# Token statistics of an encoder layer on TensorE: squares as stationary operand, a column of ones moving

### Which function is being tuned?

```python
def rms_norm(x, g):
    xf = x.astype(jnp.float32)
    y = xf * lax.rsqrt(jnp.mean(xf * xf, axis=-1, keepdims=True) + EPS)
    return (y * g.astype(jnp.float32)).astype(x.dtype)

def reference(x, ...):                    # x: (1, 8192, 2048) float32
    h = rms_norm(x, norm_mix[l])          # one sum of 2048 squares per token
    proj = h @ w_in[l]                    # q 1024 | k 256 | v 256 | ...
    ...
    k = apply_axial_rope(rms_norm(k.reshape(B, S, N_KV_HEADS, HEAD_DIM), k_norm[l]), cos, sin)
    y_attn = self_attention(q, k, v) @ w_attn_o[l]
    ...                                   # gMLP branch, memory branch, gates, output, MLP
```

### Which lines change?

stat_burst now takes each 128x128 block of squares (channels by tokens) as the stationary operand and moves one column of ones, so that a token's sum accumulates on its own partition: 64 matmuls of one column in a tile instead of 32 of 256 columns. The copy of the sums and the float32 matmuls of stat_end go; the root reads PSUM directly, in banks 0 and 1 by turns. The row form of the last two tiles comes from four float32 matmuls of the root, broadcast along the free axis, with a float32 identity, and is copied rather than rooted. One small load brings that identity.

```diff
--- before.py
+++ after.py
@@ -128,7 +128,7 @@
     wsT = B(7, [512], BF16)
     kmT = B(8, [4, 256], BF16)
     vm = B(10, [2, 512], BF16)
-    eps_col, w32 = small[:, 0:1], small[:, 2:3]
+    eps_col = small[:, 0:1]
     g_mix = [gvec[:, c:c + 1] for c in range(16)]
     g_mem = [gvec[:, 16 + c:17 + c] for c in range(16)]
     g_ffn = [gvec[:, 32 + c:33 + c] for c in range(16)]
@@ -163,9 +163,8 @@
     epsq = [B(125.75, [4], F32), B(126, [4], F32)]
     tcol = B(127, [2, 64], F32)
     trow = [B(128, [2, 4, 64], F32), B(130, [2, 4, 64], F32)]
-    sd_bc = B(132, [512], F32)
     r_bc = [B(134, [512], F32), B(136, [512], F32)]
-    w32m = B(138, [128], F32)
+    identF = B(138, [128], F32)
     gsw = B(138.5, [128], F32)
     xs = [B(140 + 8 * i, [16, 256], BF16) for i in range(4)]
     wq_g = B(172, [16, 1024], BF16)
@@ -374,31 +373,27 @@
             i.then_inc(sg("kv_mm"), 1)
 
         def stat_burst(T, j):
-            o = 256 * (j // 2)
             if j == 2:
                 w.wait_ge(sg("sq_dve"), T + 1)
             else:
                 w.wait_ge(sg("sq_act"), 3 * T + (1, 2, 0, 3)[j])
             if j == 0:
-                w.wait_ge(sg("stat_cp"), T)
-            for k in range(8):
-                c = 8 * (j % 2) + k
-                jj = c % 4
-                i = pe.matmul(psum[32 * jj:32 * jj + 32, o:o + 256], lhsT=ones[:, 0:32], rhs=sqs[j % 2][:, k],
-                              start=(c < 4), stop=(c >= 12), tile_position=(0, 32 * jj))
+                w.wait_ge(sg("rt_sd"), T - 1)
+            for s2 in range(2):
+                o = 512 * (T % 2) + 2 * (j // 2) + s2
+                for k in range(8):
+                    i = pe.matmul(psum[:, o:o + 1], lhsT=sqs[j % 2][:, k, 128 * s2:128 * s2 + 128], rhs=ones[:, 0:1],
+                                  start=j == 0 and s2 == 0 and k == 0, stop=j % 2 == 1 and k == 7, skip_group_check=True)
             i.then_inc(sg("burst"), 1)
 
-        def stat_end(T):
-            w.wait_ge(sg("stat_cp"), T + 1)
-            w.wait_ge(sg("rt_sd"), T)
-            if T - 1 >= NT - 2:
-                w.wait_ge(sg("rbc_sd"), T - 1 - (NT - 2) + 1)
+        def stat_row(T):
+            w.wait_ge(sg("rt_sd"), T + 1)
+            w.wait_ge(sg("epsq"), T - (NT - 2) + 1)
+            w.wait_ge(sg("d_identF"), 16)
             for sub in range(4):
-                i = mm(psum[:, 512 + sub:513 + sub], sd_bc[:, sub * 128:(sub + 1) * 128], w32, True, True)
-            i.then_inc(sg("st4"), 1)
-            if T >= NT - 2:
-                w.wait_ge(sg("epsq"), T - (NT - 2) + 1)
-                mm(bank(1), w32m, sd_bc, True, True).then_inc(sg("stbc"), 1)
+                i = mm(psum[:, 512 * (T % 2) + sub * 128:512 * (T % 2) + (sub + 1) * 128],
+                       bc(sdt[T % 2][:, sub:sub + 1], [128, 128]), identF, True, True)
+            i.then_inc(sg("stbc"), 1)
 
         def k_tr(T):
             w.wait_ge(sg("krope"), T + 1)
@@ -410,7 +405,7 @@
                     i = tr(bank16(4 + T % 2)[:, j * 128:(j + 1) * 128], krope[T % 2][:, sub, h * 128:(h + 1) * 128])
             i.then_inc(sg("k_tr"), 1)
 
-        w.wait_ge(sg("const"), 4)
+        w.wait_ge(sg("const"), 2)
         for q in range(4):
             for hh in range(2):
                 w.wait_ge(sg(f"d_x{hh}{q}"), 16)
@@ -422,7 +417,6 @@
                             i.then_inc(sg("kv_mm"), 1)
         for j in range(4):
             stat_burst(0, j)
-        stat_end(0)
         for T in range(NT):
             nxt = T + 1 < NT
             if T > 0:
@@ -431,7 +425,8 @@
                 kv_mm(T, 1)
                 stat_burst(T, 3)
                 kv_mm(T, 2)
-                stat_end(T)
+                if T >= NT - 2:
+                    stat_row(T)
             if nxt:
                 stat_burst(T + 1, 0)
             if T > 0:
@@ -513,7 +508,7 @@
         q_tr(6)
         for g in range(1, NB):
             scores(g)
-        w.wait_ge(sg("const"), 6)
+        w.wait_ge(sg("const"), 4)
         ahead = NB
         for g in range(NG):
             if ahead <= g + NB and ahead < NG:
@@ -963,22 +958,17 @@
             w.wait_ge(sg("burst"), 4 * T + j - 1)
             ev(sqs[j % 2], xs[H % 4][:, 8 * (j % 2):8 * (j % 2) + 8], AF.Square).then_inc(sg("sq_act"), 1)
 
-        def stat_copy(T):
+        def stat_root(T):
             w.wait_ge(sg("burst"), 4 * T + 4)
-            w.wait_ge(sg("st4"), T)
-            if T - 1 >= NT - 2:
-                w.wait_ge(sg("stbc"), T - 1 - (NT - 2) + 1)
-            ev(sd_bc, bank(0), AF.Copy).then_inc(sg("stat_cp"), 1)
-
-        def stat_root(T):
-            w.wait_ge(sg("st4"), T + 1)
             w.wait_ge(sg("const"), 1)
-            ev(sdt[T % 2], psum[:, 512:516], AF.Sqrt, scale=1.0 / D, bias=eps_col).then_inc(sg("rt_sd"), 1)
+            ss = psum[:, 512 * (T % 2):512 * (T % 2) + 4]
+            ev(sdt[T % 2], ss, AF.Sqrt, scale=1.0 / D, bias=eps_col).then_inc(sg("rt_sd"), 1)
             if T >= NT - 2:
-                o = T - (NT - 2)
-                ev(epsq[o], psum[:, 512:516], AF.Copy, scale=EPS / D, bias=EPS * EPS).then_inc(sg("epsq"), 1)
-                w.wait_ge(sg("stbc"), o + 1)
-                ev(r_bc[o], bank(1), AF.Sqrt, scale=1.0 / D, bias=eps_col).then_inc(sg("rbc_sd"), 1)
+                ev(epsq[T - (NT - 2)], ss, AF.Copy, scale=EPS / D, bias=EPS * EPS).then_inc(sg("epsq"), 1)
+
+        def stat_bc(T):
+            w.wait_ge(sg("stbc"), T - (NT - 2) + 1)
+            ev(r_bc[T - (NT - 2)], bank(T % 2), AF.Copy).then_inc(sg("rbc_sd"), 1)
 
         def kv_evac(T, sub):
             r = rtok[T % 2][:, sub:sub + 1]
@@ -1002,7 +992,6 @@
         squares(0, 0)
         squares(0, 1)
         squares(0, 3)
-        stat_copy(0)
         stat_root(0)
         for T in range(NT):
             nxt = T + 1 < NT
@@ -1013,10 +1002,9 @@
                 k_sqrt(T - 1)
                 if nxt:
                     squares(T + 1, 0)
-                stat_copy(T)
+                stat_root(T)
                 if nxt:
                     squares(T + 1, 1)
-                stat_root(T)
             else:
                 squares(1, 0)
                 squares(1, 1)
@@ -1024,6 +1012,8 @@
             kv_evac(T, 1)
             k_sq_half(T, 0)
             kv_evac(T, 2)
+            if T >= NT - 2:
+                stat_bc(T)
             if T == 14:
                 w.wait_ge(sg("d_ktab"), 32)
                 for blk, of in ((0, 1), (1, 0), (2, 3), (3, 2)):
@@ -1226,9 +1216,7 @@
             w.wait_ge(step.sem, step.n)
 
         dve.memset(eps_col, EPS).then_inc(sg("const"), 1)
-        dve.memset(w32, 1.0 / 32.0).then_inc(sg("const"), 1)
         dve.memset(ones, 1.0).then_inc(sg("const"), 1)
-        dve.memset(w32m, 1.0 / 32.0).then_inc(sg("const"), 1)
         dve.memset(m_half, -0.5).then_inc(sg("const"), 1)
         dve.memset(V[:, :, 128:129], 1.0).then_inc(sg("const"), 1)
 
@@ -1341,7 +1329,6 @@
             b = tt % 2
             w.wait_ge(sg("q_sq"), tt + 1)
             if tt == 0:
-                w.wait_ge(sg("st4"), NT)
                 w.wait_ge(sg("stbc"), 2)
             dve.reduce_sum(out=q_ss[b], in_=heads(qsc[b][0]), axis=AX.X).then_inc(sg("q_ss"), 1)
             w.wait_ge(sg("q_sd"), tt + 1)
@@ -2034,6 +2021,7 @@
         load(gvec, gvec_d, sg("d_gvec"))
         for q in range(4):
             load(wkv_f[q], wkv_d[:, 4 * q:4 * q + 4, :], sg(f"d_wkv{q}"))
+        load(identF, ident_d, sg("d_identF"))
         load(tcol, tcol_d, sg("d_ktab"))
         load(grow, grow_d, sg("d_ktab"))
         t_load(0)
```

### What does the profiler show before the change?

How to read it: one execution, slowest core, us unless ns; L and a number is a source line. 1 busy time by engine, 2 the same in 40 slices (tenths; PEclk the granted TensorE clock), 3 DMA queues, 4 the chain that set the end, 5 groups by cost and what they waited for, 6 DMA issues and landing times.

```text
span 2273.7 us, 36619 instructions; the slowest of 8 cores (2268.8 to 2273.7 us)
## 1 busy us (share of the span) xinstructions
PE 2217.6 (98%) x14020; PEld 1141.1 (50%) x14020; DVE 1161.0 (51%) x1984; ACT 977.8 (43%) x1193; POOL 68.3 (3%) x127
## 2 busy tenths in 40 slices
PE   4999998999999999999999999999999999999999
PEld 1444444777777764544444444444444444444444
DVE  1656666111111115456666662466765765766576
ACT  2666646999999981411111111234014203302410
POOL 1000000000000002000000000000000000000000
PEclk8999999999999999999999999999999999999999
DMA  9999904200002112353543459353773684575575
GB/s 187 170 181 179 175 24 78 65 29 29 29 29 42 54 35 42 67 96 71 96 81 75 86 98 222 100 125 75 189 163 75 149 195 82 112 185 130 102 169 156
DMA packets 33769, 241.42 MB, mean 106 GB/s; under 512 B 3648, under 2 KB 3904, under 8 KB 16320
## 3 DMA queue, kind: packets, MB, share of 16 engines
q0 software_dynamic: 13968, 153.26, 37.9%
q1 hardware_dynamic: 19632, 85.82, 11.5%
HBM read 368.21 MB, written 24.12 MB: 173 GB/s over the span
## 4 chain that ended last, share of the span: by engine, by line
PE 77%; ACT 17%; DVE 2%; issue 2%; DMA 1%; POOL 0%; DVEq 0%; ACTq 0%; POOLq 0%
PE psum L885 32%; PE psum L361 31%; ACT arena L953 17%; PE psum L750 11%; DMA arena<-xT_all 1%; DVE arena L1222 1%; PE psum L505 1%; PE psum L387 1%; PE psum L364 1%; POOL arena L1924 0%; POOL arena L1941 0%; DVE arena L1370 0%; DVE arena L1454 0%; DVE arena L1346 0%; DVE arena L1490 0%
## 5 line engine op out<-in xcount | busy, mean ns | idle before, releaser
L361 PE MATMUL psum<-arena 128*128 128x512 bf16 (+3 forms) x4436 | 1001.2, 370 | 35.1 <-DMA arena<-xT_all 24.0
L953 ACT ACTIVATE arena<-psum 128x1536 bf16<-128x1536 f32 (+3 forms) x584 | 610.0, 1166 | 916.1 <-PE psum L885 496.5
L885 PE MATMUL psum<-arena 128*128 128x512 bf16 x3472 | 750.6, 379 | 1.7 <-DVE arena L1222 1.7
L1222 DVE TENSOR_TENSOR arena<-arena 128x1024 bf16<-128x1024 bf16 (+7 forms) x1071 | 624.8, 626 | 66.2 <-PE psum L361 18.6
L361 PEld LDWEIGHTS psum<-arena 128*128 128x128 bf16 (+1 forms) x4436 | 407.7, 101 | 447.3 <-issue 59.9
L885 PEld LDWEIGHTS psum<-arena 128*128 128x128 bf16 x3472 | 339.1, 98 | 413.1 <-issue 6.0
L1222 DVE TENSOR_TENSOR arena<-arena,psum 128x512 f32<-128x512 f32 x462 | 317.0, 687 | 396.3 <-PE psum L885 182.2
L953 ACT ACTIVATE arena<-arena 128x512 bf16<-128x512 f32 (+4 forms) x378 | 286.4, 767 | 274.6 <-DVE arena L1222 213.5
L505 PEld LDWEIGHTS psum<-arena 128*128 128x128 bf16 x4096 | 260.5, 97 | 82.5 <-issue 2.2
L505 PE MATMUL psum<-arena 128*128 128x129 bf16 x4096 | 289.5, 219 | 0.5 <-ACT arena L953 0.3
L750 PE MATMUL psum<-arena 128*128 128x512 bf16 x1176 | 261.0, 379 | 2.5 <-DVE arena L1222 2.5
(11 more groups left out here) (54 smaller groups left out, 215.1 us busy)
## 6 DMA issues: line engine op xcount, KB each, us to landing
arena<-wp POOLq DMA_DIRECT2D x16, 2048.0 KB, 14.8
arena<-wup POOLq DMA_DIRECT2D x16, 2048.0 KB, 15.0
arena<-wdn POOLq DMA_DIRECT2D x16, 2048.0 KB, 17.7
arena<-xT_all POOLq DMA_DIRECT2D x30, 1024.0 KB, 11.5
outT<-arena SPq DMA_DIRECT2D x14, 1024.0 KB, 9.0
arena<-outT SPq DMA_DIRECT2D x12, 1024.0 KB, 21.8
arena<-hsum_d SPq DMA_DIRECT2D x9, 1024.0 KB, 6.5
arena<-wq SPq DMA_DIRECT2D x16, 512.0 KB, 12.4
```

Of the source, the lines that this page charges most:

```text
L361: return pe.matmul(out, lhsT=lhsT, rhs=rhs, start=start, stop=stop)
L885: m = pe.matmul(bank(at), lhsT=a[:, k], rhs=b[:, k], start=start and k == ks[0], stop=k == 7, skip_group_check=True)
L953: return act.activation(out=out, in_=in_, func=func, **kw)
L1222: return dve.tensor_tensor(out=out, in0=in0, in1=in1, op=op)
```

### What were the times without the change?

| | |
|---|---|
| three runs, us | 2276.09 median, 2274.38 to 2446.94 |
| profiled execution | 2275.23 us, span of its slowest core 2273.7 us |
| spans of the 8 cores | 2268.8 to 2273.7 us |
| busy: PE, DVE, ACT | 98%, 51%, 43% of the span |
| 170 to 290 us: PE, DVE, ACT busy | 119.43, 76.50, 78.38 of 120 us |
| same stretch: granted TensorE clock, DMA engines busy | 1.00, 0.89 |
| matmuls of 512 columns at L885 | 3472, busy 750.6 us |
| L387 (stat_burst), 128x256 bf16, 32-column weights | 512, busy 26.8 us |
| L361, 128x1 float32 (stat_end) | 128 records, busy 16.1 us |
| L361, 128x512 float32 (stat_end, last two tiles) | 4 records, busy 2.2 us |
| ACT idle after L387, 50 to 320 us | 45.1 us, 28 times |

### What was predicted before the run?

TensorE was taken to bound the key/value stage: 12 us less from the tiles, perhaps 3 us from the start and last two tiles, 2 us taken back by loads, giving 2263 us, range 2255 to 2281 us.

### What happened to the run time?

Run time went down by 0.61%.

| | before | after |
|---|---|---|
| median of 10 runs, us | 2274.75 | 2260.52 |
| ratio to before, 95% interval | 1 | 0.9939, 0.9928 to 0.9949 |
| spans of the 8 cores in the profile, us | 2268.8 to 2273.7 | 2251.8 to 2256.9 |
| one regular tile of the key/value stage, us, all cores | 16.80 | 15.86, but for one tile of core 4 |

The account below looks back on a forecast made before the run.

Parts of the forecast that it names:

- TensorE bounds the stage and a gain there reaches the end whole: Key/value stage: TensorE, busy 119.43 of 120 us, sets the pace; its gain per tile counts 15 times.
- The float32 matmuls that redistributed the sums: stat_end, each key/value tile: these matmuls hold TensorE 0.79 us, which the change removes.
- A one-column matmul with weights of its own: New bursts, 64 per tile: 23 to 30 ns each in rows of 16, priced from the memory branch.
- The way to a slower kernel: New bursts: weight loads can't hide, 56 ns per matmul, 1.05 us more per tile, kernel 2292 us.
- The net gain per tile: Key/value tile: 2.53 us go, 1.5 to 1.9 us come; net 0.8 us less, 12 us in all.
- The start and the last two tiles: Both ends of the stage: a copy, a root and TensorE's waits behind ScalarE go, perhaps 3 us more gained.
- The loads were to take 2 us back: Key/value stage: DMA engines must keep up with a tile 5% shorter and may take back 2 us.
- The 0.89: Busy share of the DMA engines that the prediction used for its term on loads.

### Why was the prediction right, and which terms were off?

Main cause. In the key/value stage TensorE's program order sets the pace, and per tile of 512 tokens the change took 0.94 us off it, from 16.80 to 15.86 us on every core. Of this, 0.79 us are the four float32 matmuls of one column that redistributed the sums. Put back alone into the changed kernel, they made the tile 16.67 us and the kernel 9.4 us longer (2269.93 against 2260.52 us). Turned to bf16 alone in the kernel before, with its copy, waits and order kept, they left a tile of 16.10 us and a kernel of 0.9964 of the time. With only the copy on ScalarE put back, nearly every tile stayed at 15.86 us. The other 0.15 us are the bursts, 1.74 us before and 15.86 - 64 x 0.216 - 0.45 = 1.58 us after.

- TensorE bounds the stage and a gain there reaches the end whole: held on the median core. The stage lost 14.8 us between its first transposes and the second query block on core 0; the median core of an execution lost 15.6 us in all, the slowest core, and with it the kernel, 14.2 us.
- The float32 matmuls that redistributed the sums were to cost 0.79 us a tile: held; 0.81 us when put back.
- A one-column matmul with weights of its own was to cost 23 to 30 ns in rows of 16, read from a place in the memory branch where two stand in a row: held. It took 24.7 ns, and with each one issued twice the additional ones took 25.0 ns. The way to a slower kernel, 56 ns each as for a transposed block, fell with it: a tile would have taken 17.9 us.
  The Trainium skill, "TensorE: Matmul & The Clock Gate", section "Back-to-back issue gap", gives as the gap of an isolated matmul about 60 cycles, an issue floor of some 25 ns, for 1 to 64 columns at full clock; the two measured figures, 24.7 and 25.0 ns, agree, though each of these matmuls has a weight load beside it. For a stream of such pairs of 128 columns the same section gives about 81 ns each; here eight transposes of 128 columns took 0.45 us, 56 ns each, and the measurement decides. Its section "Weight-path perf modes" has the fast load of weights on when there are 128 of them and their type is not float32. That fits the two prices measured here, 0.79/4 = 198 ns for a float32 matmul of one column and 0.09/4 = 23 ns for a bf16 one, though no run here separates the weight load from the matmul's passes.
- The net gain per tile was put at 0.8 us and is 0.94. This is the term that was a little off: 1.5 to 1.9 us were allowed for the new bursts, and 1.58 us came, near the low end.
- The start and the last two tiles were to lose a copy, a root and waits, 3 us: about 2. The last two steps and the one after lost 1.70, 1.67 and 0.18 us on core 0, 1.67 us beyond the ordinary 2 x 0.94. From the first burst to the first transposes, medians over the cores are 28.4 and 27.0 us, of which 0.94 is the ordinary tile, so about 0.5 us is left, within the scatter between cores.
- The loads were to take 2 us back, as the DMA engines, 0.89 busy, must keep up with a shorter tile: about 2 us, but the share of the DMA engines was read too simply. Over the executions the slowest core was on average 1.9 us behind the median one before and 3.9 us in the changed kernel, 5.1 us with the float32 matmuls turned to bf16, 5.9 us with a copy on ScalarE put back, and 1.9 us with the float32 matmuls put back (tile 16.67 us). That late tiles make this difference is seen in the profiled executions alone: one core of eight lost 1.04 us to one in the changed kernel, and five lost 0.6 to 7.5 us in the run with a copy on ScalarE. With half of the one-column matmuls left out, one core lost 11 us to two long tiles, more than the 9.6 us that shorter bursts saved over the same twelve tiles. With the copy in and three quarters of the query weights not loaded, no regular tile on any core was late.
  The 0.89 stood for a later stretch of one core; from 50 to 170 us it was 0.93 to 1.00 before, with no late tile, and 0.98 to 1.01 after, with one, and where three quarters of the query weights were not loaded it was still 1.00 on two cores, so it was a poor guide. What the prediction didn't name is the path: the late tiles come through the query weights, which VectorE waits for, and its fixed order hands that on to ScalarE and TensorE.

The sum was 13 us less than before and 14.2 us came. The tiles gave 15 x 0.94 = 14.1 us instead of 12, the two ends about 2 us instead of 3, and about 2 us went to the slowest core's lag, as forecast. The rest of the distance from 2263 to 2260.52 us is the kernel before, measured at 2274.75 us here and at 2276.09 us for the forecast.

### What carries over to other kernels?

Look first for small float32 matmuls on the engine that sets the pace: four of one column cost 0.79 us a tile here, and turning them to bf16 alone, where that rounding can be borne, won 0.70 of the 0.94 us. Sums over partitions that are needed per token cost little as matmuls with the data as bf16 weights and a single column of ones: here 25 ns for 128x128 elements, and the result lies where the next step wants it, without a copy or a float32 matmul. Price such a form from any place in the trace where the same shape stands back to back, even if only in twos. When the engine that sets the pace gets faster, look for single long tiles on single cores, by steps from tile to tile on every core and not by averages, and at the longest single wait for each load; the share of the DMA engines, near 1.00 with and without late tiles here, doesn't tell.

### What did the runs show of the hardware that was not expected?

- Four float32 matmuls of one column (eight records) took 0.79 us, four of bf16 in the same place 0.09 us: nearly nine times less.
- With DMA engines 0.93 to 1.01 busy, loads of 512 KB of query weights took up to 21.4 us to land in the kernel before and up to 23.8 us with half of the one-column matmuls left out. There the loss came on each of the six cores that kept their clock mainly as one to three jumps of 1.4 to 8.2 us, with nearly all other tiles exactly at TensorE's pace, and not as a slower pace.
- A share of the DMA engines of 1.00 stood for 161 to 163 GB/s on two cores with three quarters of the query weights not loaded, and for up to 200 GB/s in the changed kernel.
